# Hybrid decoder layer on eight cores: a larger ring of weight buffers, one channel block beside the keys, attention values held stationary

## What was changed

- The ring has 16 slots instead of 11. Room comes from the buffers of the second channel block of phase A, a third buffer of the gates, second buffers of norm, decay and gate weights, and others that now share a place.
- Phase A accumulates channel block 0 alone with the keys; block 1 gets four steps of its own, as the others. Its batches and those up to block 14 take the units before the tail; block 15 has an empty first batch and five units in the second.
- The first x unit and the first wx unit are sent in two pieces each, and split piece by piece.
- Attention starts one block earlier (ATT 3). Values (64 columns) are stationary and the transposed probabilities of four heads (256 columns) move, so the result comes out with channels on the partitions. The gate g_attn is transposed before that, and the softmax's reciprocal multiplies the probabilities.
- Decays, norms and the scan are done block by block instead of two by two, with two buffers.
- The first 7 instead of 8 blocks' outputs go into the part of `rn` before the tail. The residual is loaded after block 15's matmuls.

```diff
-RING = 11
+RING = 16
...
 BEFORE = [(g, k) for g in GROUPS for k in range(GROUP_KS[g])]
-BEFORE += [(("rn", p), k) for p in range(2) for k in range(HK)]
-HELD = [(("rn", p), k) for p in range(2) for k in range(HK, KT - 2)]
-HELD, LAST_HELD = HELD[:-1], HELD[-1]
-TAIL = {0: HELD[:1], 1: HELD[1:], 2: [(("rn", 0), KT - 2), (("rn", 0), KT - 1)], 3: [LAST_HELD, (("rn", 1), KT - 2)],
+EARLY = 7
+BEFORE += [(("rn", p), k) for p in range(2) for k in range(EARLY)]
+HELD = [(("rn", p), k) for p in range(2) for k in range(EARLY, KT - 2)]
+TAIL = {0: HELD[5:6], 1: HELD[6:-1], 2: [(("rn", 0), KT - 2), (("rn", 0), KT - 1)], 3: [HELD[-1], (("rn", 1), KT - 2)],
         4: [(("rn", 1), KT - 1)] + [(("out", 0), k) for k in range(4)],
         5: [(("out", 0), k) for k in range(4, HK)] + [(("out", 1), k) for k in range(HK)],
         6: [(("out", 0), k) for k in range(HK, KT)], 7: [(("out", 1), k) for k in range(HK, KT)]}
-BATCHES = [(t, j) for t in range(2, KT) for j in (1, 3)]
+BATCHES = [(t, j) for t in range(1, KT - 1) for j in (1, 3)]
 BATCH = {b: BEFORE[len(BEFORE) * i // len(BATCHES):len(BEFORE) * (i + 1) // len(BATCHES)] for i, b in enumerate(BATCHES)}
-STEPS = [("A", u) for u in range(XU)] + [(t, j) for t in range(2, KT) for j in range(4)] + [("T", i) for i in range(len(TAIL))]
-ATT = 4
+BATCH[KT - 1, 1] = []
+BATCH[KT - 1, 3] = HELD[:5]
+STEPS = [("A", u) for u in range(XU)] + [(t, j) for t in range(1, KT) for j in range(4)] + [("T", i) for i in range(len(TAIL))]
+ATT = 3
...
-        if j in (0, XU // 2):
-            STREAM += [("wx", 0, 2 * j // XU), ("x", j, 0), ("wx", 1, 2 * j // XU), ("kv", j, 0)]
+        if j == 0:
+            STREAM += [("x", 0, 0), ("wx", 0, 0), ("kv", 0, 0)]
         else:
             STREAM += [("x", j, 0), ("kv", j, 0)]
+        if j == XU // 2 - 2:
+            STREAM.append(("wx", 0, 1))
         if j == XU - 1:
-            STREAM.append(("wx", 2, 0))
+            STREAM.append(("wx", 1, 0))
         ITEMS.append(("first", j, 0))
...
-        NR = 3
+        NR = 2
         rec = sb("rec", [P, NR, S])
         drive = sb("drive", [P, NR, S])
-        norm = sb("norm", [P, 2, S])
-        decay_sq = sb("decay_sq", [P, 2, S])
+        norm = sb("norm", [P, S])
+        decay_sq = sb("decay_sq", [P, S])
...
+                if s == 0:
+                    raw_x, raw_w = raw_of(("x", 0, 0)), raw_of(("wx", 0, 0))
+                    for piece, (x_cols, w_cols) in enumerate([(slice(0, S), slice(0, UK * P)), (slice(S, UNIT), slice(UK * P, UNIT))]):
+                        sp_eng.dma_start(raw_x[:, x_cols], x_units[0][:, x_cols]).then_inc(first_landed[piece], 16)
+                        sp_eng.dma_start(raw_w[:, w_cols], wx_units[0][:, w_cols]).then_inc(first_landed[2 + piece], 16)
+                if s < 2:
+                    continue
...
-            pool.wait_ge(attn_saved, 1)
-            pool.dma_start(resid[:, :, :], residual).then_inc(last_landed, 16)
+            pool.wait_ge(attn_saved, 2)
             for n in range(2):
                 for half in range(2):
                     pool.dma_start(ln_gb[OWN * half:OWN * half + OWN, n, :, :].rearrange("p a n -> p (a n)"),
                                    ln[n, half].partition_broadcast(OWN)).then_inc(last_landed, 16)
+            pool.wait_ge(items_done, DONE["rec", KT - 1, 1])
+            pool.dma_start(resid[:, :, :], residual).then_inc(last_landed, 16)
...
-                V.tensor_tensor(heads, heads, soft[:, 5, :].unsqueeze(2).broadcast_to([P, PAIRS, HD]), ALU.mult).then_inc(ga_ready, 1)
+                V.tensor_tensor(probs[:, :, :], probs[:, :, :], soft[:, 5, :].unsqueeze(2).broadcast_to([P, PAIRS, KEYS]), ALU.mult
+                                ).then_inc(probs_ready, 1)
             def gate_attention(rd):
                 dve.wait_ge(pv_done, rd + 1)
-                dve.wait_ge(ga_ready, 1)
-                cols = slice(4 * HD * rd, 4 * HD * rd + 4 * HD)
-                V.tensor_tensor(g_attn[:, cols], misc[:, 0, cols], g_attn[:, cols], ALU.mult).then_inc(attn_gated, 1)
+                dve.wait_ge(ga_saved, 1)
+                tiles = attn_t[:, 4 * rd:4 * rd + 4, :].rearrange("p t n -> p (t n)")
+                V.tensor_tensor(tiles, misc[:, 0, 0:4 * OWN], tiles, ALU.mult).then_inc(attn_saved, 1)
...
             def weigh_values(rd):
                 pe.wait_ge(prev_saved, rd + 1)
                 pe.wait_ge(own_saved, rd + 1)
-                for j in range(4):
+                for part in range(2):
                     for half in range(2):
                         rows = slice(OWN * half, OWN * half + OWN)
-                        at = HD * (4 * rd + j)
                         v = KV_HEADS * HD + HD * (2 * rd + half)
-                        mm(misc[rows, 0, at:at + HD], probs_prev[:, j, rows], kv_prev[:, v:v + HD], start=True, stop=False)
-                        ins = mm(misc[rows, 0, at:at + HD], probs_own[:, j, rows], kv_own[:, v:v + HD], start=False, stop=True)
+                        values, weights = (kv_prev, probs_prev) if part == 0 else (kv_own, probs_own)
+                        ins = mm(misc[rows, 0, 0:4 * OWN], values[:, v:v + HD], weights[:, :, rows], start=(part == 0), stop=(part == 1))
                 ins.then_inc(pv_done, 1)
...
-                    h = 2 * j // XU
-                    for t in range(2):
-                        pe.wait_ge(wx_lo_ready, WX_NUMBER["wx", t, h] + 1)
-                        if t == 0:
-                            pe.wait_ge(x_lo_ready, j + 1)
-                        for kk in range(UK):
-                            recurrence_part(t, UK * j + kk)
+                    for k in range(UK * j, UK * j + UK):
+                        if k in (0, HK):
+                            pe.wait_ge(wx_lo_ready, 1 if k == 0 else wx_number(0, 1))
+                        elif k == UK:
+                            pe.wait_ge(wx_lo_ready, 2)
+                        pe.wait_ge(x_lo_ready, x_number(k))
+                        recurrence_part(0, k)
                     pe.wait_ge(kv_lo_ready, j + 1)
                     previous_keys(j)
...
-                    pe.wait_ge(wx_lo_ready, WX_NUMBER["wx", c, h] + 1)
-                    if h == 0:
+                    pe.wait_ge(wx_lo_ready, wx_number(c, h))
+                    if h == 0 and c >= 2:
                         pe.wait_ge(conv_tap, 3 * (c - 1))
                     for k in range(HK * h, HK * h + HK):
                         ins = recurrence_part(c, k)
                     ins.then_inc(items_done, 1)
-                    if c == 2:
-                        recurrent_gates(h)
-                    elif h == 0:
+                    if h == 0:
                         recurrent_gates(c - 1)
                     continue
...
+                if step == TURNED_AT["ga", 0]:
+                    pe.wait_ge(*read_of(("ga", 0)))
+                    pe.wait_ge(biased, 2)
+                    turn_blocks(misc[:, 1, :], g_attn).then_inc(ga_turned, 1)
+                if step in ((ATT + 2, 1), (ATT + 2, 3)):
                     turn_probs(j // 2)
-                if step == (ATT + 2, 1):
-                    pe.wait_ge(attn_gated, 2)
-                    turn_blocks(misc[:, 1, :], g_attn[:, :]).then_inc(attn_turned, 1)
...
-                        if k >= HK:
+                        if k >= EARLY:
```

More of the change, by code:

```diff
@@ L95, with wx_number, x_number @@
 GATED_AT = {g: next_step(SIGMOID_AT[g]) for g in GROUPS if g[0] in ("ga", "gr")}
-TURNED_AT = {g: next_step(GATED_AT[g], (1, 3)) for g in GROUPS if g[0] == "gr"}
+TURNED_AT = {g: next_step(GATED_AT[g], (1, 3)) for g in GROUPS if g[0] in ("ga", "gr")}
 READ_AT = {g: next_step(STEP_OF[g]) for g in GROUPS if g[0] in ("q", "at")}
[L100 to L106, removed]
+def wx_number(t, h):
+    return 2 * t + h + 2
+def x_number(k):
+    return k + 1 if k < UK else k // UK + 2
 def free_after(item):
@@ L115, in free_after @@
         return DONE["first", a, 0]
-    if kind == "wx" and a < 2:
-        return DONE["first", 4 * b, 0] - 0.7
+    if kind == "wx" and a == 0:
+        return DONE["first", (XU // 2 - 1) * b, 0] - 0.7
     if kind == "wx":
-        return (DONE["rec", a, 0] if b else DONE["rec", a - 1, 1] if a > 2 else DONE["first", XU - 1, 0]) - 0.3
+        return (DONE["rec", a, 0] if b else DONE["rec", a - 1, 1] if a > 1 else DONE["first", XU - 1, 0]) - 0.3
     return DONE[item]
@@ L241, in hybrid_layer @@
         zeros_ready = sem("zeros_ready")
+        first_landed = [sem(f"first_landed{i}") for i in range(4)]
         gate_landed = [sem("gate_landed0"), sem("gate_landed1")]
@@ L317, in slot_free @@
                 if kind == "x":
-                    sp_eng.wait_ge(x_lo_ready, a + 1)
+                    sp_eng.wait_ge(x_lo_ready, x_number(UK * a + 1))
                 elif kind == "wx":
-                    sp_eng.wait_ge(wx_lo_ready, WX_NUMBER[before] + 1)
+                    sp_eng.wait_ge(wx_lo_ready, wx_number(a, b))
                 elif kind == "kv":
```

(133 more changed lines are left out.)

145 lines of the change are left out of this document (50 added, 95 removed).

## The program it belongs to

```python
q, k, v, g_attn, x_rnn, g_rnn, m_attn, m_rnn = split(x @ w_in)   # x 512 x 2048, all float32
attn = sliding_window_attention(q, k, v, sinks, rel_bias)        # 16 heads of 64, 4 kv heads, window 128
y_attn = (attn * silu(g_attn)) @ w_attn_out                      # 1024 x 2048
xc = causal_depthwise_conv(x_rnn, conv_w, conv_b)                # 4 taps
r = sigmoid(blockdiag(xc, w_r) + b_r); i = sigmoid(blockdiag(xc, w_i) + b_i)   # 16 blocks of 128
log_a = -8 * r * softplus(-lam); a = exp(log_a)
h = scan(a, sqrt(-expm1(2 * log_a)) * i * xc)                    # over the 512 positions
y_rnn = (h * silu(g_rnn)) @ w_rnn_out                            # 2048 x 2048
mixed = sigmoid(m_attn) * y_attn + sigmoid(m_rnn) * y_rnn
out = layer_norm(alpha * x + mixed @ w_out, ln_g, ln_b)          # w_out 2048 x 2048
```

## Baseline

| | |
|---|---|
| timed, median of 3 runs | 480.58 us (480.55 to 481.18) |
| profiled execution, its own time | 481.22 us |
| span of its slowest core, core 5 (cores: 474.4 to 479.4) | 479.4 us |
| PE matmul busy | 447.4 us, 93% |
| DVE busy, ACT busy | 193.8 us, 182.0 us |
| DMA | 140.98 MB, mean 294 GB/s |
| DMA queues, share of 16 engines | 87.2% q1, 4.4% q0, 0.2% q8 |
| PE own matmuls from raw (L885) | 115.5 us busy, x512 |
| PE waits for raw_more units | 8.8 us |
| SyncE waits for own matmuls to free a slot | 204.1 us, 142 times |

### One profiled run, no edit

How to read it: one execution, slowest core, us unless ns; L and a number is a source line. 1 busy time by engine, 2 the same in 40 slices (tenths; PEclk the granted TensorE clock), 3 DMA queues, 4 the chain that set the end, 5 groups by cost and what they waited for, 6 DMA issues and landing times.

```text
span 479.4 us, 5022 instructions; the slowest of 8 cores (474.4 to 479.4 us)
## 1 busy us (share of the span) xinstructions
PE 447.4 (93%) x1932; PEld 244.5 (51%) x1932; DVE 193.8 (40%) x297; ACT 182.0 (38%) x254; POOL 9.4 (2%) x20
## 2 busy tenths in 40 slices
PE   8799889999999999999999999999999999976763
PEld 2566565556555675555555555556556554321111
DVE  2576352563555402733463247315530825310014
ACT  3463251922582206422742364246226545300000
POOL 3000100000000002000000000000000000000000
PEclk9999989999999989999999999999999999989997
DMA  7999569999999767999999999999999999999991
GB/s 207 310 327 231 97 188 318 342 335 315 333 331 271 218 212 216 289 346 331 343 326 327 338 325 320 318 315 322 305 323 300 321 330 340 335 324 331 342 313 48
DMA packets 40743, 140.98 MB, mean 294 GB/s; under 512 B 4709, under 2 KB 6805, under 8 KB 40720
## 3 DMA queue, kind: packets, MB, share of 16 engines
q1 hardware_dynamic: 39456, 136.86, 87.2%
q0 software_dynamic: 1264, 3.81, 4.4%
HBM read 139.08 MB, written 1.57 MB: 293 GB/s over the span
## 4 chain that ended last, share of the span: by engine, by line
PE 78%; DMA 17%; DVE 2%; SPq 1%; issue 0%; ACT 0%; DVEq 0%
PE own_bank L885 26%; PE xr_bank L858 13%; PE xr_bank L859 12%; PE xr_bank L860 12%; DMA raw<-own_units 10%; PE misc L885 4%; DMA raw_more<-own_units 4%; DMA raw<-x_units 3%; PE own_bank L875 1%; PE gate_bank L896 1%; PE gate_bank L898 1%; PE gate_bank L897 1%; SPq L337 1%; PE misc L947 1%; PE misc L946 1%; PE misc L867 1%
## 5 line engine op out<-in xcount | busy, mean ns | idle before, releaser
L885 PE MATMUL own_bank<-raw,x_own 128*64 128x512 f32 x512 | 115.5, 597 | 1.1 <-DMA raw<-own_units 1.1
L858 PE MATMUL xr_bank<-xt,wx_hi 128*128 128x512 f32 x240 | 99.4, 414 | 5.0 <-DVE xc L575 3.3
L859 PE MATMUL xr_bank<-xt,wx_hi 128*128 128x512 f32 x240 | 95.8, 399 | 0.0
L860 PE MATMUL xr_bank<-xt,wx_lo 128*128 128x512 f32 x240 | 95.1, 396 | 0.0
L885 PEld LDWEIGHTS own_bank<-raw,x_own 128*64 128x64 f32 x512 | 34.4, 136 | 68.4 <-issue 64.9
L858 PEld LDWEIGHTS xr_bank<-xt,wx_hi 128*128 128x128 f32 x240 | 46.1, 192 | 39.1 <-issue 28.9
L575 DVE SCALAR_TENSOR_TENSOR xc<-xr_bank,chan_sb,xc 128x511 f32<-128x511 f32 (+2 forms) x48 | 35.9, 748 | 61.6 <-ACT xc L403 60.5
L567 DVE TENSOR_TENSOR wx_lo<-raw,wx_hi 128x1024 fp32r<-128x1024 f32 x30 | 36.7, 1222 | 53.7 <-ACT wx_hi L395 53.5
L860 PEld LDWEIGHTS xr_bank<-xt,wx_lo 128*128 128x128 f32 x240 | 46.2, 192 | 10.5
L859 PEld LDWEIGHTS xr_bank<-xt,wx_hi 128*128 128x128 f32 x240 | 46.3, 193 | 8.7
L422 ACT ACTIVATE rec<-gate_bank,chan_sb 128x512 f32<-128x512 f32 x16 | 11.0, 687 | 90.2 <-PE gate_bank L898 90.2
(11 more groups left out here) (152 smaller groups left out, 448.4 us busy)
## 6 DMA issues: line engine op xcount, KB each, us to landing
raw<-own_units SPq DMA_DIRECT2D x176, 512.0 KB, 10.8
raw<-wx_units SPq DMA_DIRECT2D x32, 512.0 KB, 9.0
raw_more<-own_units SPq DMA_DIRECT2D x32, 512.0 KB, 19.1
raw<-x_units SPq DMA_DIRECT2D x8, 512.0 KB, 14.9
raw<-kv_units SPq DMA_DIRECT2D x8, 512.0 KB, 15.3
gate_raw<-gate_units SPq DMA_DIRECT2D x16, 128.0 KB, 9.1
bias_rows<-probs_prev POOLq DMA_DIRECT2D x1, 1024.0 KB, 13.2
ln_gb<-ln POOLq DMA_DIRECT2D x4, 256.0 KB, 14.0
```

The lines of the kernel that those rows point to most:

```text
L858: mm(bank, hi, xt[:, k, 0, :], start=(k == 0), stop=False)
L859: mm(bank, hi, xt[:, k, 1, :], start=False, stop=False)
L860: return mm(bank, lo, xt[:, k, 0, :], start=False, stop=(k == KT - 1))
L885: ins = mm(bank[rows], tokens[:, k, :], weights[:, CHUNK * n:CHUNK * n + CHUNK], start=(k == 0), stop=(k == last))
```

## A guess before measuring

PE was taken to bound the kernel to the last recurrence matmul, DMA the tail: 386 + 59 + 9.3 (norm, store) + 1.2 (span to timed) = 455.5 us, plus 2 us: 458 us, 8 times in 10 between 451 and 468.

## Timing with the edit

The kernel now needs 4.5% less time.

The changed kernel took 460.13 us (median of four: 457.98, 459.99, 460.27 and 480.13) beside 480.88 us before. Executions in which the cores of one die or both show a lower clock and a longer time (that of 480.13 us, one of four with three parts undone, two of four with three gate buffers, one of the seven of the kernel before taken beside these) are left out of all ratios and ranges. The ratio of the means is 0.9548, 95% interval 0.9507 to 0.9589, so it is 21.7 us or 4.5% faster. The profiled execution took 459.99 us; its slowest core, core 3, has a span of 458.1 us.

What follows compares the result with a forecast made beforehand.

Steps and rivals of the forecast that it cites:

- the end of the last recurrence matmul: End of the part where PE is busy throughout: near 386 us, 12 us earlier than the 397.8 us before.
- the stretch behind it: Tail after the last recurrence matmul: 34 units and the residual's transfer, 59 us, set by DMA; PE needs only 44 us.
- a ring that is not always full: Allowance for weight buffers not all filled when the tail begins: 2 us added to the sum of 455.5 us.
- Phase A, in which one channel block is accumulated beside the keys: Start of the kernel: without block 1 a step takes 3.9 us instead of 5.3, ending at 46 us instead of 58.3.
- the second step: Second step of the opening phase, now without one unit ahead of its data: should begin near 19 us.
- the seven steps behind it: Remaining steps of the opening phase, 3.9 us each, ending it at 46 us.
- the wait for the first own units: After the opening phase: this wait and the convolution's pause go, 10.8 us in the chain, about 7 us real loss.
- the 340 us that were forecast: From the opening phase's end to the last recurrence matmul: 339.5 us before, plus 11.5 and 3.5, minus about 7 and 7.5.
- The values were put at 7.5 us: Attention: 32 pieces of 0.26 us become about 1.8 us; with the clock and DMA dips behind them, 7.5 us saved.
- The floor of 452 us from the DMA's busy time: Whole kernel: queues busy 92% of the span, about 440 us; with start and end, no faster than near 452 us.
- The way to a slower kernel: Block-by-block decays delay PE 2 us in each of 15 blocks: about 488 us; slower by over 0.2% had chance 0.04.

Runs made afterwards that it cites:

- three parts undone: Changed kernel with 11 ring slots, the small value matmuls of before issued in addition, and block 15's held units back in its batches: 477.64 us, ratio 0.9911.

## Review

### Why the prediction was right, and where its steps missed

The forecast was 458 us, between 451 and 468, with a chance of 0.94 of faster; 460.13 us was measured. Direction and mechanism held. That the number came so close is in part luck: the end of the last recurrence matmul was put 8.4 us too early on the slowest core and the stretch behind it 5.0 us too long, which leaves 3.4 us, and the 2 us added for a ring that is not always full covered more than half of these.

**What made the kernel faster.** It is 21.7 us faster than before. The largest single cause is the attention values. With the 16 small matmuls of each round issued again in addition, the changed kernel lost 10.0 us; with only four of the 16 kept, the kernel before gained 8.0 us. The second is the ring of weight buffers. With 11 slots instead of 16 the changed kernel lost 5.7 us. The first and third of these differences carry about 2.3 us either way, the second 1.2 us. Undoing both, together with the order of block 15's own units, lost 17.5 us; all else in the change is worth 4.3 us. In the middle of the kernel PE is the limit and the ring is full, so PE time saved there moves the end nearly one to one (the last recurrence matmul 8.4 us earlier and the time 8.0 us shorter; 11.3 us later and 10.0 us longer). Behind the last recurrence matmul the transfers are the limit, so each further slot filled by then saves one transfer, 1.64 us by the run with 11 slots. Part of the gain behind that matmul is not attributed: in the mean of the cores this stretch shrank by 16.1 us and by 10.6 units moved, of which the five slots are 8.2 us and 5.6 units. Four units that are used earlier now are the candidate for the rest, less the residual, which is now loaded there; none of this was run alone.

**The start and the middle were mis-sized: the last recurrence matmul was put at 386 us and ended at 394.4 us on the slowest core.** Phase A, in which one channel block is accumulated beside the keys, was to end at 46 us and ended at 48.5. Splitting the first transfers let the first recurrence matmul start at 8.5 instead of 10.7 us, but PE then waited 3.0 us for the first keys' unit to be split, and the second step began at 19.6 us, not 19. Most of the other 1.9 us are in the seven steps behind it, put at 3.9 us each: five took 3.96 to 4.1 us, and two took about 4.5 us with a wait of 0.40 us and one of 0.54 us of other matmuls. The larger miss was to count the wait for the first own units, with the slow clock behind it, as gone. On the slowest core PE waited 2.9 us again for a unit landing at 62.9 us; its matmuls behind that wait, at the clock's lower level of 1.2 GHz, took 0.43 us each instead of 0.24 up to 69.0 us. That is another 2.6 us: nine matmuls 0.19 us longer and one unit 0.9 us longer. With the 2.5 us of phase A these make 8.0 of the 8.4 us. Core 0 had no such wait. It ended phase A at 47.1 us and its last recurrence matmul at 387.1 us, so its middle took the 340 us that were forecast. The eight cores end phase A between 47.1 and 50.7 us and the last recurrence matmul between 387.1 and 394.4 us; the metric is the slowest one's.

**The stretch behind it was put at 59 us and took 54.0 us.** The forecast was 35 transfers (34 units and the residual not yet in SBUF) at 1.68 us. The size of one was nearly right: the DMA moved 321 GB/s there on the slowest core, 1.63 us a unit, and 319 GB/s in the same stretch of the kernel before, 1.64 us a unit. The forecast's 1.68 us had divided those 72.3 us by 43 units, and 44.0 were moved. The count was the larger miss: 33.1 units were moved, not 35. Of the 50 units still to be used and the residual, 18 were thus in SBUF by then, instead of the 16 of a full ring. With 11 slots it was 12.4, and with own units used again between the halves of block 15 it was 15.7 of 16. So the extra ones come with leaving that place empty, while transfers already go into the space of x. By stretches of 10 us from 400 to 440 us the rate is 317 to 344 GB/s. The Trainium skill, "DMA: Bandwidth & Descriptors", section "Where 436 GB/s comes from", puts the limit of HBM to one core at about 358 GB/s. These stretches agree, a little below it; but from 194.7 to 206.1 us the same core took 383 GB/s, so for 11 us a core can be above that figure, and here the measurement decides.

**The values were put at 7.5 us** for replacing 16 small matmuls a round by four large ones. Leaving out 12 of the 16 in the kernel before saved 8.0 us, and adding the 16 to the changed one cost 10.0 us, so the term was if anything a little small. The mechanism is as forecast: 0.26 us a piece, and a clock that dips behind them.

**The floor of 452 us from the DMA's busy time** was no fixed cost: for the same bytes the queues were busy 94.0% of 458.1 us afterwards, 431 us instead of 440. Nor was idle time the explanation. The DMA's idle time between 48 and 72 us is about 9.5 us on the slowest core of the kernel before; filling part of it there, with a third buffer for the gate weights, left the time at 480.65 and 482.29 us, beside 481.19 to 483.08 us.

**The way to a slower kernel did not come.** It was that the block-by-block decays put ScalarE's and VectorE's chain on PE's path, 2 us in each of 15 blocks. ScalarE's busy time rose from 182.0 to 211.1 us, with 16 table loads of 1.28 us at each of three lines. PE waited for this chain once, 1.9 us at the tail. The order of block 15, part of the change, is worth nothing in time here: with it undone the ratio was 0.9535 instead of 0.9548. With it undone PE waits 6.1 us for the last block's scan and then works to the end; with it PE waits for transfers instead.

### What to carry to other kernels

Where one stretch is bound by PE with a full ring and the last by transfers, add up two things: when the last PE-bound matmul ends, and how many transfers are then still missing. An idle DMA before that point was worth nothing where the ring filled again (here 170 GB/s followed where 318 had been). Price a transfer by the bytes that the profile shows for the stretch and not by a count of slots, since space that opens shortly before adds units to those already there (18 instead of 16 here). Take the start from the worst core, since a wait there also brings the slow clock. And look at both limits of the last stretch: here a PE that ends 3.9 us later with fewer units left came out at the same time.

### What the hardware showed that was not expected

A small float32 matmul with 64 moving columns took 0.26 us; with the values stationary, four matmuls of 256 columns took 1.01 us, 0.25 us each. The count fell to a quarter, the time of one stayed. The Trainium skill, "TensorEngine Tiling (Array Packing)", section "When to Use Tiling", advises to swap the stationary and the streaming operand and tile the columns where the streaming side has 64 or fewer. For the swap the trace agrees, with 4.1 us a round before and 1.01 us after; both kernels already place two halves of 64 stationary columns side by side.

PE's clock fell behind those small matmuls although PE had no idle time in the records. In the run that issued them again, on its slowest core, the stretches from 156 and from 180 us have PE busy for 12.00 of 12 us and a clock of 0.75 and 0.72; without them the stretch from 156 to 180 us has 1.00. From 144 to 204 us the clock of the kernel before is 0.94 to 0.97 on all eight cores, with PE busy for 60.00 of 60 us; it is 1.00 on all eight of the changed kernel, and on all eight of the kernel before with four of the 16 left. It does not fall every time: with the matmuls issued again, cores 1, 5 and 7 stayed at 1.00 and ended the last recurrence matmul at 399.2 to 400.6 us, while cores 2 and 6, which dipped behind both rounds, ended it at 405.2 and 405.3 us. A busy PE in the profile is thus no sign that the clock stays up.
